# Gated delta rule in a hybrid decoder block on 8 cores: 32x32 diagonal blocks inverted in one group on VectorE, instead of 16x16 blocks in two groups and one more doubling level on TensorE

### Which function is being tuned?

```python
def chunk_gated_delta_rule(q, k, v, g, beta):          # c = 64, s = 1024, 4 heads
    ...
    diff = g[..., :, None] - g[..., None, :]
    decay = jnp.where(incl, jnp.exp(jnp.where(incl, diff, 0.0)), 0.0)
    k_beta = k * beta[..., None]
    a_strict = jnp.where(strict, jnp.einsum('bhnid,bhnjd->bhnij', k_beta, k) * decay, 0.0)
    t_inv = lax.linalg.triangular_solve(a_strict + eye, jnp.broadcast_to(eye, a_strict.shape),
                                        left_side=True, lower=True)
    u = jnp.einsum('bhnij,bhnjd->bhnid', t_inv, v * beta[..., None])
    ...
    def step(state, xs):
        v_new = u_c - jnp.einsum('bhck,bhkv->bhcv', w_c, state)
        ...
        state = state * jnp.exp(gl_c)[..., None, None] + jnp.einsum('bhck,bhcv->bhkv', kd_c, v_new)

def hybrid_mixer(h, ...):
    (gq, gk, gv, gz, ga, gb, nq, nkv, ngate, sq, sk, sv, merge_logits) = jnp.split(h @ w_in, ...)
    # delta rule, native sparse attention and stick-breaking attention, merged by gates
```

### Which lines change?

- The diagonal blocks have 32x32 elements (D32, 256 KB for all tiles in place of D16), all 128 of them are solved in one group, with 31 steps, after the preparation of all four pairs and after the token-major scaling of pair 0. blA and R stand for that time where the first pair's Z tiles are.
- The mask and the reduction that packed the blocks on VectorE are gone; ScalarE copies the four blocks of a tile instead.
- Level 4 (products y4, z4, t4 and what VectorE and ScalarE did in it) is gone.
- The 18 filler products ahead of the first token turns are gone. 146 more slices stand behind the token turns of pair 0; the 20 more behind the last preparation and the 24 more in the levels of pair 0 are taken away, and the others change through SCALE.
- On SyncE's queue each tile's blocks are stored as soon as they are there, all blocks are loaded together, and the inverses return together behind piece 7's load.

```diff
     f = lambda m: m.astype(np.float32)
     gdn = [f(row <= col), np.where(row <= col, 0.0, NEG).astype(np.float32), np.ones((P, P), np.float32)]
     row, col = row % HALF, col[:, 0:HALF]
-    gdn += [f(row == col), f(row // 16 == col // 16)]
-    for level in (4, 5):
-        b = 1 << level
-        gdn.append(f((row // b % 2 == 0) & (col // b == row // b + 1)))
+    gdn += [f(row == col), f(row // 32 == col // 32), f((row // 32 % 2 == 0) & (col // 32 == row // 32 + 1))]
...
-        SOLVED = 16
+        SOLVED = 32
...
-        D16 = at("D16", 170.25, [TB, GH, SOLVED])
-        blA, R, outer = (at(n, kb, [SOLVED, SOLVED]) for n, kb in (("blA", 172.25), ("R", 173.25), ("outer", 174.25)))
+        D32 = at("D32", 170.25, [TB, GH, SOLVED])
+        blA, R, outer = at("blA", 154.25, [SOLVED, SOLVED]), at("R", 164.25, [SOLVED, SOLVED]), at("outer", 174.25, [256])
...
-        GROUPS, GT = 2, TB // 2
         blk_in = nc.dram_tensor("blk_in", (TB, P, GH, SOLVED), F32).ap()
-        blk_out = nc.dram_tensor("blk_out", (GROUPS, P, SOLVED, SOLVED), F32).ap()
+        blk_out = nc.dram_tensor("blk_out", (P, SOLVED, SOLVED), F32).ap()
 
         PAIRS = TB // 2
-        LV = range(4, 7)
+        LV = range(5, 7)
...
-        GA = Steps(sem("gdn_act"), both("x3") + [n for l in LV for n in both(f"y{l}", f"x{l}")][:-2] + both("v"))
-        GV = Steps(sem("gdn_dve"), both("scaled") + [n + ab for ab in "AB" for n in ("z3", "u4")] +
-                   [n for l in LV for n in (both("u5") if l == 4 else []) + both(f"z{l}")] +
+        GA = Steps(sem("gdn_act"), both("x4") + [n for l in LV for n in both(f"y{l}", f"x{l}")][:-2] + both("v"))
+        GV = Steps(sem("gdn_dve"), both("scaled") + [n + ab for ab in "AB" for n in ("z4", "u5")] + [n for l in LV for n in both(f"z{l}")] +
                    [n + ab for ab in "AB" for n in ("seen", "u", "sd", "s")])
-        pre_gram, pre_exp = sem("pre_gram"), sem("pre_exp")
+        pre_gram, pre_act = sem("pre_gram"), sem("pre_act")
         PV = Steps(sem("pre_dve"), [n + ab for ab in "AB" for n in ("dm", "dg")] +
-                   [n + ab for ab in "AB" for n in ("dp", "a", "m", "r")])
+                   [n + ab for ab in "AB" for n in ("dp", "a")])
+        PRE_ACT = [n for q in range(PAIRS) for n in (("expA", q), ("expB", q)) + ((("blocksB", q - 1),) if q else ()) +
+                   (("blocksA", q),)] + [("blocksB", PAIRS - 1)]
+
+        def pre_set(eng, name, t):
+
+            eng.wait_ge(pre_act, PRE_ACT.index((name + "AB"[t % 2], t // 2)) + 1)
...
         SLICES = JOBS * PER_JOB
         PRE = [f"pre{t}" for t in range(TB)]
         POINTS = PRE + [f"{q}{n}" for q in range(PAIRS) for n in PE_STEPS]
-        FILL = {"tokB": 14, "xzB": 6, "y4B": 6, "z4B": 6, "t4B": 6, "y5B": 6, "z5B": 6, "t5B": 6, "y6B": 6, "z6B": 3} | {
-            n: 8 for n in SCAN}
-        weights = [10] * (TB - 1) + [44] + [FILL.get(n, 0.5) + (24 if (q, n) == (0, "z6B") else 0) for q in range(PAIRS) for n in PE_STEPS]
-        FIRST_SLICES = 36
+        FILL = {"tokB": 14, "xzB": 6, "y5B": 6, "z5B": 6, "t5B": 6, "y6B": 6, "z6B": 3} | {n: 8 for n in SCAN}
+        weights = [10] * (TB - 1) + [24] + [FILL.get(n, 0.5) for q in range(PAIRS) for n in PE_STEPS]
+        FIRST_SLICES, BESIDE_SOLVE, SOLVE_AT = 36, 146, POINTS.index("0tokB")
         fixed, flexible = sum(weights[:TB]), sum(weights[TB:])
-        SCALE = (SLICES - FIRST_SLICES - fixed) / flexible
+        SCALE = (SLICES - FIRST_SLICES - fixed - BESIDE_SOLVE) / flexible
         slices_after = [FIRST_SLICES + sum(weights[:i + 1]) if i < TB else
-                        FIRST_SLICES + fixed + round(sum(weights[TB:i + 1]) * SCALE) for i in range(len(weights))]
+                        FIRST_SLICES + fixed + (BESIDE_SOLVE if i >= SOLVE_AT else 0) + round(sum(weights[TB:i + 1]) * SCALE)
+                        for i in range(len(weights))]
 
         def slices_before(point):
             i = POINTS.index(point)
@@ -737,13 +738,6 @@
             if n == PER_JOB - 1:
                 last.then_inc(half_done, 1)
 
-        def idle_slices(pe, i, n):
-
-            j, part = divmod(i, PER_JOB)
-            done = j if part else j - 1
-            pe.wait_ge(half_evac, done)
-            keep_busy(PS[:, 6 + (1 - j % 2 if part else j % 2), 0:P], n)
...
-            def blocks_in(g):
-
-                for t in range(GT * g, GT * g + GT):
-                    PV.wait(sp, t // 2, "r" + "AB"[t % 2])
-                    sp.dma_start(blk_in[t], D16[:, t]).then_inc(blk_stored, 16)
-                sp.wait_ge(blk_stored, 16 * GT * (g + 1))
-                if g:
-                    sp.wait_ge(solved, g)
+            def blocks_stored(t):
+
+                pre_set(sp, "blocks", t)
+                sp.dma_start(blk_in[t], D32[:, t]).then_inc(blk_stored, 16)
+
+            def blocks_in():
+
+                sp.wait_ge(blk_stored, 16 * TB)
                 for h in range(GH):
-                    sp.dma_start(blA[32 * h:32 * h + 32],
-                                 blk_in[GT * g:GT * g + GT, :, h].rearrange("t (b j) i -> (t b) j i", j=SOLVED)).then_inc(
+                    sp.dma_start(blA[32 * h:32 * h + 32], blk_in[:, :, h].rearrange("t (b j) i -> (t b) j i", j=SOLVED)).then_inc(
                         blk_loaded, 16)
 
-            def blocks_out(g):
-
-                sp.wait_ge(solved, g + 1)
-                sp.dma_start(blk_out[g], R[:]).then_inc(out_stored, 16)
-                sp.wait_ge(out_stored, 16 * (g + 1))
-                src = blk_out[g].rearrange("(h2 c t p b) j i -> c p (b j) t h2 i", h2=2, c=2, t=GT, p=2)
+            def blocks_out():
+
+                sp.wait_ge(solved, 1)
+                sp.dma_start(blk_out, R[:]).then_inc(out_stored, 16)
+                sp.wait_ge(out_stored, 16)
+                src = blk_out.rearrange("(h2 c t p b) j i -> c p (b j) t h2 i", h2=2, c=2, t=TB, p=2)
                 for c in range(2):
                     for p in range(2):
                         for h2 in range(2):
-                            sp.dma_start(D16[HB[c], GT * g:GT * g + GT, 2 * h2 + p], src[c, p][:, :, h2]).then_inc(
-                                out_loaded, 16)
+                            sp.dma_start(D32[HB[c], :, 2 * h2 + p], src[c, p][:, :, h2]).then_inc(out_loaded, 16)
             for piece in range(AHEAD_IN):
                 piece_in(piece)
-            for q in range(AHEAD_IN):
-                if q == 1:
-                    blocks_in(0)
-                if q == 2:
-                    blocks_out(0)
-                piece_out(q)
-                piece_in(q + AHEAD_IN)
-                if q == 2:
-                    blocks_in(1)
-            blocks_out(1)
+            for t in (0, 1):
+                blocks_stored(t)
+            piece_out(0)
+            piece_in(4)
+            for t in range(2, 6):
+                blocks_stored(t)
+            piece_out(1)
+            for t in (6, 7):
+                blocks_stored(t)
+            blocks_in()
+            piece_in(5)
+            piece_out(2)
+            piece_in(6)
+            piece_out(3)
+            piece_in(7)
+            blocks_out()
             for piece in range(2 * AHEAD_IN, NST + AHEAD_IN):
...
-                    idle_slices(pe, slices_before("0tokA"), 18)
                     PV.wait(pe, PAIRS - 1, "aB")
                 for ab, x in enumerate("AB"):
                     t = 2 * q + ab
@@ -903,7 +900,7 @@
                     turn(bank(ab, 0), cT[:, 0:GH, s])
                     step("tok" + x, turn(bank(ab, 1), cT[:, GH:2 * GH, s]))
                 for ab, x in enumerate("AB"):
-                    GV.wait(pe, q, "z3" + x)
+                    GV.wait(pe, q, "z4" + x)
                     step("xz" + x, turn_pairs(bank(ab, 0), ZC[ab]))
                 for l in LV:
                     for ab, x in enumerate("AB"):
@@ -922,10 +919,7 @@
                     if l < LV[-1]:
                         for ab, x in enumerate("AB"):
                             GV.wait(pe, q, f"z{l}{x}")
-                            if l + 1 < LV[-1]:
-                                step(f"t{l}{x}", turn_pairs(bank(ab, 0), ZC[ab]))
-                            else:
-                                step(f"t{l}{x}", turn(bank(ab, 0)[TOP, :, TOP], Z[ab][TOP, :, TOP], ident[TOP, TOP]))
+                            step(f"t{l}{x}", turn(bank(ab, 0)[TOP, :, TOP], Z[ab][TOP, :, TOP], ident[TOP, TOP]))
...
+
+            def diagonal(t):
+
+                PV.wait(act, t // 2, "a" + "AB"[t % 2])
+                for r in range(0, P, SOLVED):
+                    last = copy(D32[r:r + SOLVED, t], AC[t][r:r + SOLVED, :, r % HALF:r % HALF + SOLVED])
+                last.then_inc(pre_act, 1)
             for q in range(PAIRS):
                 for ab, x in enumerate("AB"):
                     catch_up(f"pre{2 * q + ab}")
                     PV.wait(act, q, "dg" + x)
-                    nc.scalar.activation(DT[ab][:], DT[ab][:], ACT.Exp).then_inc(pre_exp, 1)
```

(68 more changed lines are left out.)

### Where does the old version spend its time?

One profiled execution on the slowest core, in us unless ns is written; L12 is line 12 of the kernel. 1 busy time (PEld: TensorE's weight loads), 2 busy tenths in 40 slices (PEclk: granted clock), 3 DMA queues, 4 the chain that ended last, 5 costly groups with the idle time before them and its releaser, 6 DMA issues.

```text
span 732.7 us, 10403 instructions; the slowest of 8 cores (720.2 to 732.7 us)
## 1 busy us (share of the span) xinstructions
PE 694.5 (95%) x4275; PEld 543.9 (74%) x4275; DVE 415.1 (57%) x618; ACT 293.1 (40%) x379; POOL 152.9 (21%) x188
## 2 busy tenths in 40 slices
PE   8999999999899999999999997989999899999996
PEld 6786668888777788787888664646666688788884
DVE  4714305446897533233232456896764597987874
ACT  5612124135121201212112464447644846766662
POOL 2212222246322222223231014460500000000000
PEclk9998998999999999999999998589999989988889
DMA  7926200101123222111118686222262799799950
GB/s 237 285 76 228 92 30 0 62 30 56 65 68 82 63 73 58 59 58 59 58 48 265 217 249 210 58 79 67 85 216 101 238 333 298 216 346 341 339 185 29
DMA packets 31281, 103.65 MB, mean 141 GB/s; under 512 B 12497, under 2 KB 13185, under 8 KB 25090
## 3 DMA queue, kind: packets, MB, share of 16 engines
q1 hardware_dynamic: 31024, 102.89, 44.2%
q10 hardware_dynamic: 210, 0.09, 0.1%
HBM read 94.98 MB, written 8.00 MB: 141 GB/s over the span
## 4 chain that ended last, share of the span: by engine, by line
PE 79%; DVE 15%; ACT 5%; issue 1%; ACTq 0%; DVEq 0%
PE PS L1858 17%; PE PS L735 17%; PE PS L258 14%; PE PS L847 5%; PE PS L1223 4%; PE PS L490 3%; PE PS L1567 2%; PE PS L852 2%; PE PS L1590 1%; PE PS L1574 1%; PE PS L878 1%; PE PS L207 1%; PE PS L478 1%; PE PS L400 1%; DVE cum L1778 1%
## 5 line engine op out<-in xcount | busy, mean ns | idle before, releaser
L1844 DVE TENSOR_TENSOR late_lo<-ring,late_hi 128x2048 fp32r<-128x2048 f32 x41 | 93.6, 2291 | 19.0 <-ACT late_hi L1840 18.8
L236 POOL CAST w_hi<-w_raw 128x256 fp32r<-128x256 f32 (+1 forms) x74 | 36.0, 526 | 270.9 <-PE PS L735 149.1
L735 PE MATMUL PS<-hT_lo,w_hi 128*128 128x512 f32 (+1 forms) x224 | 89.5, 400 | 0.0
L735 PE MATMUL PS<-hT_hi,w_hi 128*128 128x512 f32 (+1 forms) x224 | 89.4, 399 | 0.0
L735 PE MATMUL PS<-hT_hi,w_lo 128*128 128x512 f32 (+1 forms) x224 | 89.3, 399 | 0.0
L1840 ACT ACTIVATE late_hi<-ring 128x2048 fp32r<-128x2048 f32 x41 | 78.0, 1912 | 23.9 <-PE PS L1858 21.3
L241 POOL TENSOR_TENSOR w_lo<-w_raw,w_hi 128x256 fp32r<-128x256 f32 (+1 forms) x74 | 77.7, 1079 | 1.9
L258 PE MATMUL PS<-hT_hi,w_hi 128*128 128x512 f32 x144 | 59.2, 411 | 1.9 <-DVE hT_lo L315 1.9
L258 PE MATMUL PS<-hT_hi,w_lo 128*128 128x512 f32 x144 | 57.9, 402 | 0.0
L258 PE MATMUL PS<-hT_lo,w_hi 128*128 128x512 f32 x144 | 57.7, 400 | 0.0
L735 PEld LDWEIGHTS PS<-hT_hi,w_lo 128*128 128x128 f32 x224 | 42.8, 191 | 7.8
(11 more groups left out here) (347 smaller groups left out, 1384.8 us busy)
## 6 DMA issues: line engine op xcount, KB each, us to landing
ring<-in_w_own SPq DMA_DIRECT2D x42, 1024.0 KB, 10.2
gate_raw<-in_w_own SPq DMA_DIRECT2D x24, 512.0 KB, 5.0
w_raw<-in_w_ctx SPq DMA_DIRECT2D x23, 512.0 KB, 4.0
own_raw<-in_w_own SPq DMA_DIRECT2D x4, 2048.0 KB, 10.5
staged<-staging SPq DMA_DIRECT2D x12, 512.0 KB, 4.2
xin<-in_x SPq DMA_DIRECT2D x8, 512.0 KB, 6.6
svraw<-staged SPq DMA_DIRECT2D x1, 2048.0 KB, 10.4
skT<-staged SPq DMA_DIRECT2D x2, 1024.0 KB, 7.2
```

The costliest lines, as they stand in the source:

```text
L236: cast = nc.gpsimd.tensor_copy(w_hi[b][:, ks], w_raw[b][:, ks])
L735: last = nc.tensor.matmul(PS[:, 6 + half, s.start - 512 * half:512], w[b][:, k, :], r[:, k, s], start=(n == 0), stop=(n == PER_JOB - 1))
L1844: nc.vector.tensor_tensor(late_lo[i % NSPLIT][:], ring[i % NRAW][:], late_hi[i % NSPLIT][:].bitcast(F32), ALU.subtract).then_inc(late_low, 1)
```

### How fast was the old version?

| | |
|---|---|
| median of 3 runs | 737.37 us (735.55 to 787.16) |
| profiled execution | 734.54 us, span of its slowest core 732.7 us |
| spans of cores 0 to 7 | 720.2, 724.5, 722.0, 724.8, 730.3, 732.7, 732.7, 732.7 us |
| busy over the span, TensorE / VectorE / ScalarE / GpSimd | 694.5 / 415.1 / 293.1 / 152.9 us |
| chain that ended last | TensorE 79%, VectorE 15%, ScalarE 5% |
| from 250 to 400 us, TensorE busy | 25.0 us in each 25 us; VectorE 6.6 to 11.7 us |
| granted clock from 200 to 300 us | 1.00 of full speed |
| TensorE's waits from 160 to 420 us | 4.8 us in 4 waits for VectorE's product AO (L1019), others 0.3 us or less |
| VectorE's mask and reduction per tile (L1022, L1024) | 8 of 0.51 us and 8 of 0.60 us |
| median time from issue to landing | blk_in 3.5 us (32 KB), blA 2.8 us (32 KB), blk_out 1.7 us (128 KB), D 2.4 us (16 KB) |
| a VectorE product of 128x256 fp32 (ZC, L1057) | 0.42 to 0.44 us |

### What was predicted before the run?

TensorE was taken to bound the kernel where the change acts. 14.5 us gained less 6 us lost gave 8.5 us less, from 737.4 to about 729 us, with a range of 722.5 to 736 us.

### What happened to the run time?

The edit cost 0.71% of the run time.

The changed kernel takes 741.13 us (median of 22 runs), the kernel before 735.05 us in the same rounds: a ratio of 1.0071, with a 95% interval of 1.0055 to 1.0087. It is 0.7% slower, some 5 us. In many executions of every kernel here some cores show a lower mean granted clock and end some 12 us or more after the others, and a ratio here is formed only from executions near their kernel's quickest, while a median in us is over all of them, so that a ratio is not the quotient of two medians.

A forecast was written before the change was run, and what follows sets the result against it.

The forecast's parts named there:

- 6 us lost: TensorE's stand before the returned inverses: a 44 us round trip against 38 us of work beside it.
- TensorE bounds the stage: From about 183 to 400 us TensorE limits the kernel, so the end moves by what TensorE loses or gains there.
- Savings of 14.5 us: TensorE's gain: level 4 11 us, 18 filler products about 2 us, waits for VectorE in the preparation 1.5 us.
- The preparation, counted with 1.5 us: Of TensorE's 4.8 us of waits for VectorE in the preparation, 1.5 us was counted as gained.
- The work beside the solve, 38 us: 161 projection products, 0.225 us apart, and 16 turns on TensorE during the round trip: 38 us.
- The round trip, 44 us: After the last tile is prepared: copies, store, loads, 23 us solve, storing R, loads and expansion, together 44 us.
- its rival: Slower transfers, slower solve operations and a falling clock in the long wait: about 745 us; no chance of its own given.
- The strongest way to the other side: Transfers 10 us more, solve 6 more, clock falls; TensorE stands 22 us or more, about 745 us; no separate chance.
- No new wait in the later steps: Later steps keep nearly their filling (scale 1.005 after 1.052), so no new wait was expected there.

### Why was the prediction wrong?

The prediction said 729 us, 14.5 us gained and 6 us lost; measured was a loss of about 5 us. The main cause is the wait of TensorE for the inverses: the round trip of the one group, from the last tile's product to the turned inverses, took 49.6 us on core 5 and 54.0 us on core 4, while the work put beside it lasted 38.6 us. TensorE stood 11.0 to 15.4 us on the cores at full clock, and worked at half clock for some us behind that. Without the wait the stage takes 13.8 us less than before where the clock stays up; the wait takes that back, and two falls of the clock take some 5 to 6 us more. With the solve cut to 15 of its 31 steps (the short solve below), and all else as it is, the wait was gone and the kernel took 0.9853 of the time before, where the whole changed kernel took 1.0071: 2.2%, some 16 us, hang on the wait. That is more than the change gains. The remedy points the same way: with 44 more slices beside the solve the wait was 1.6 to 5.8 us and the kernel took 0.9872 of the time before.

Point by point:

- **TensorE bounds the stage: right.** With the wait gone its savings reached the end: the short solve took 714.27 against 728.77 us before on one chip, and its cores at the higher mean clock had a median span of 706.2 against 715.7 us.
- **Savings of 14.5 us: right in size.** From the last decay turn to the own tile's first attention product core 1 took 199.4 us before and 185.6 us with the short solve, at a clock of 1.00 in both: 13.8 us, for level 4 and the 18 filler products that the change removes. These were sized at 2 us and took 4.2 us. The preparation, counted with 1.5 us, gave 0.6 to 1.2: TensorE's waits for VectorE's last product of a tile (AO) went from 4.8 to 5.4 us down to 4.1 to 4.2 us. On six cores of the short solve the clock fell for a while late in the stage, and the median saving was 10.2 us.
- **The work beside the solve, 38 us: right**, 38.6 us.
- **The round trip, 44 us: the step that failed.** On the cores at full clock the way out, sized at 10.1 us, took 10.0 to 12.3 us; the way back, sized at 10.5 us, took 10.5 to 12.1 us; the memsets and the expansion, sized at 0.5 us, took 1.2 us. The largest miss is the solve, 23 us predicted and 27.3 to 28.9 us measured. Its operations alone cost what was said: 0.42 us at 252 to 256 elements. But on core 5 eight of 207 to 247 elements took 0.79 to 0.84 us each, about twice the 0.37 to 0.42 us of the same sizes elsewhere, in two spells of 3.4 and 3.3 us. On GpSimd's timeline of the same core:

```profile
229.54 3.35 POOL L238 TENSOR_TENSOR w_lo<-w_raw,w_hi 128x256 fp32r<-128x256 f32 x4
...
240.54 3.27 POOL L238 TENSOR_TENSOR w_lo<-w_raw,w_hi 128x256 fp32r<-128x256 f32 x4
...
250.73 2.76 POOL L238 TENSOR_TENSOR w_lo<-w_raw,w_hi 128x256 fp32r<-128x256 f32 x4
```

  The slow operations start from 229.75 to 232.34 and from 240.74 to 243.25 us, all while the first two ran; the third ran after the solve. On core 4 even an operation of 31 elements took 0.76 us at 251.22, where it took 0.19 us at 223.87, and there GpSimd's subtraction ran from 251.19 to 253.95. Over all 8 cores the 68 operations of the solve that lay mainly beside this subtraction took 0.65 to 0.84 us, whatever their size, and the 335 beside no work of GpSimd 0.19 to 0.43 us. Eight operations at 0.4 us more make 3.3 of the 4.3 us missed; those beside GpSimd's casts were mostly some 0.1 us longer. In the kernel before, no operation of the solve lay beside the subtraction, so its rows could not show this. No run took the overlap away, so the cause is read from the traces and not tested. The Trainium skill says in "SBUF — State Buffer", section "Who interferes with whom", that a VectorE instruction with two SBUF inputs contends with a GpSimd instruction that reads SBUF; by that rule these pairs would lengthen each other, and the trace agrees (VectorE 0.19 us alone and 0.76 us beside the subtraction, GpSimd's four subtractions 2.76 us alone and 3.35 us beside the solve).
- **The wait itself was priced by its length only: the second miss.** Right behind the wait the granted clock was 0.50, the lower of its two levels (1.2 in place of 2.4 GHz), and slices came every 0.42 us in place of 0.23. The prediction's sum has no term for this; only its rival named it. With 14.6 us of filler products that kept TensorE busy through the wait the clock stayed at 1.00 there, and the stage's stretch fell from a median of 204.3 to 200.9 us. The Trainium skill's "TensorE: Matmul & The Clock Gate", section "Why this matters for your kernels", advises against idle gaps between bursts of matmuls because throughput then drops in the middle of a kernel; this trace agrees (1.00 before the wait, 0.50 behind it). The stretch less the wait was 190.4 to 192.0 us on the cores at full clock, against 185.6 and 185.9 us on the two cores of the short solve whose clock never fell: this fall and the later one below cost some 5 to 6 us together. At the end the filler through the wait brought 4.4 us on the cores at the higher mean clock (median span 723.0 without, 718.6 us with it) and 1.5 us on the others, but the time of the slowest core stayed (medians of 737.78 and 737.70 us); more of its cores were at the lower clock, and whether the filler does that is not shown.
- **The strongest way to the other side**, a wait of 22 us or more and 745 us, named slower operations and a falling clock, and both came, with too little weight given to them: 11 to 15 us of wait were enough. The 10 us more for transfers did not come; they were at most 2.2 us longer out and 1.6 back.
- **No new wait in the later steps: nearly right in size, but the third miss.** The changed kernel has 1.2 us of new waits for VectorE's ZC products (the inverses, expanded and masked) in the last pair, on core 5 at 372 us, one of them beside GpSimd's subtraction, and 0.7 us for vb, where the kernel before had 0.2 us in all. Behind them the clock fell again: 0.52 and 0.79 in the two stretches of 5 us from 375 us on core 5, and 0.90 to 0.93 from 350 to 400 us on all six cores that had the full clock until the wait. In the short solve this late fall parts the cores with 188.3 to 190.4 us from the two with 185.6 and 185.9, so it costs 2.4 to 4.8 us. What brings it is not settled: those two cores had 1.2 and 1.4 us of waits for ZC without it, and the kernel with 44 more slices beside the solve had it on no core, with 11% less filling in the later steps and 1.3 us of waits for vb. The change was slower for where its slices stood, not for what it computes.

### What carries over to other kernels?

When a transfer, a serial solve and a transfer back are made one group, sum that round trip with what other engines run beside the solve included, and set it against the work beside it on the slowest core, not on a typical one; here 44 against 38 us on paper was 50 to 54 against 39. Leave slack in the filling rather than fit it: moving 44 slices (and two transfers with them) out of later steps, where their absence cost 0.6 us of waits, turned 0.7% slower into 1.3% faster. A wait of the bounding TensorE costs its length and the products right behind it at the lower clock: here 11 to 15 us of wait, and some 5 to 6 us for the clock, with a second, later fall.

### What did the runs show of the hardware that was not expected?

- VectorE's operations on two SBUF tensors took 0.65 to 0.84 us in place of 0.19 to 0.43 while GpSimd's tensor subtraction ran, nearly whatever their size (0.76 us even for 31 elements).
- A filler of 9.2 us that left 2.2 to 4.9 us of idle time did not keep the clock: on core 5 the granted clock fell to 0.50 behind it as behind the whole wait, and on all eight cores it was below 1.00 from 250 to 300 us (0.90 to 0.97, against 0.86 behind the whole wait).
- Times add up within the stage: where the clock stayed at 1.00 the short solve took 185.6 and 185.9 us, and the kernel with 14.6 us of filler through the wait 200.1 to 200.2 us.
- Keeping the clock up in one stage reached the end of single cores (4.4 us at the higher mean clock, 1.5 us at the lower), but not the time of the slowest core. At the lower clock were 38 of 48 cores with the filler, 24 of 48 without it and 54 of 88 in the kernel before.
